# A two-block transformer kernel: second-query projections of two token tiles, and ten selection rounds, moved into the first attention steps of each layer of the second block

**Profile.** How to read it: one execution, slowest core, us unless ns; L and a number is a source line. 1 busy time by engine, 2 the same in 40 slices (tenths; PEclk the granted TensorE clock), 3 DMA queues, 4 the chain that set the end, 5 groups by cost and what they waited for, 6 DMA issues and landing times. The chain is left out here.

```text
span 1907.5 us, 23673 instructions
## 1 busy us (share of the span) xinstructions
PE 1803.3 (95%) x8741; PEld 1244.7 (65%) x8741; DVE 971.5 (51%) x1906; ACT 685.8 (36%) x1276; POOL 186.6 (10%) x274
## 2 busy tenths in 40 slices
PE   3999998998798999999999999999999999999997
PEld 1445674333335556778888888865668788888886
DVE  3699754522227876742222246669658232222565
ACT  2025732111112248532333335431683233332453
POOL 1100002111102530010000000025101000000000
PEclk8999999999999999999999999999999999999999
DMA  9254049999997000321333435450003123334453
GB/s 373 114 190 164 13 180 356 405 419 418 391 377 280 1 1 24 122 67 44 88 102 96 142 134 188 160 208 1 23 2 136 52 66 89 109 88 154 152 190 121
DMA packets 155547, 297.60 MB, mean 156 GB/s; under 512 B 11648, under 2 KB 108928, under 8 KB 142144
## 3 DMA queue, kind: packets, MB, share of 16 engines
q1 hardware_dynamic: 149984, 286.71, 41.4%
q0 software_dynamic: 5472, 9.70, 1.4%
HBM read 291.13 MB, written 15.20 MB: 161 GB/s over the span
## 5 line engine op out<-in xcount | busy, mean ns | idle before, releaser
L307 PE MATMUL bank<-ht_hi,gate_up_hi 128*128 128x512 f32 x704 | 273.9, 389 | 0.0
L309 PE MATMUL bank<-ht_hi,gate_up_lo 128*128 128x512 f32 x704 | 273.9, 389 | 0.0
L308 PE MATMUL bank<-ht_lo,gate_up_hi 128*128 128x512 f32 x704 | 273.9, 389 | 0.0
L2812 PE MATMUL bank<-arena 128*128 128x512 f32 (+3 forms) x640 | 188.5, 453 | 0.2
L2366 DVE TENSOR_TENSOR arena<-arena,bank 128x512 f32 (+1 forms) x44 | 30.3, 688 | 270.2 <-ACT arena L1490 270.2
L2812 PEld LDWEIGHTS bank<-arena 128*128 128x128 f32 x640 | 111.8, 191 | 73.0 <-issue 62.6
L2371 DVE TENSOR_TENSOR down_lo<-down_whole,down_hi 128x1024 fp32r<-128x1024 f32 x88 | 107.8, 1224 | 83.9 <-ACT product_hi L1499 83.7
L309 PEld LDWEIGHTS bank<-ht_hi,gate_up_lo 128*128 128x128 f32 x704 | 132.1, 188 | 27.6
L307 PEld LDWEIGHTS bank<-ht_hi,gate_up_hi 128*128 128x128 f32 x704 | 132.1, 188 | 27.4
L308 PEld LDWEIGHTS bank<-ht_lo,gate_up_hi 128*128 128x128 f32 x704 | 132.1, 188 | 27.3
L2360 DVE TENSOR_TENSOR gate_up_lo<-gate_up_whole,gate_up_hi 128x2048 fp32r<-128x2048 f32 x44 | 100.9, 2293 | 73.9 <-ACT gate_up_hi L1484 73.5
(11 more groups left out here) (407 smaller groups left out, 3051.3 us busy)
## 6 DMA issues: line engine op xcount, KB each, us to landing
gate_up_whole<-w_gu SPq DMA_DIRECT2D x88, 512.0 KB, 5.0
down_whole<-w_down SPq DMA_DIRECT2D x88, 512.0 KB, 3.3
arena<-w_down_e SPq DMA_DIRECT2D x33, 1024.0 KB, 16.1
arena<-w_gate_e SPq DMA_DIRECT2D x32, 1024.0 KB, 15.4
arena<-w_up_e SPq DMA_DIRECT2D x32, 1024.0 KB, 20.4
arena<-w_ada SPq DMA_DIRECT2D x5, 4096.0 KB, 21.5
arena<-w_in SPq DMA_DIRECT2D x4, 2048.0 KB, 17.0
w_o_whole<-w_o SPq DMA_DIRECT2D x2, 4096.0 KB, 15.4
```

What stands on the lines that cost most here:

```text
L307: pe.matmul(ps, xh, wh, start=start, stop=False)
L308: pe.matmul(ps, xh, wl, start=False, stop=False)
L309: return pe.matmul(ps, xl, wh, start=False, stop=stop)
L2812: ins = pe.matmul(ps[:, 0:b - a], HT[:, c, t * P:(t + 1) * P], w_in2[j][:, c], start=c == 0, stop=c == C8 - 1)
```

**Timings so far.**

| what | value |
|---|---|
| median of three runs | 1910.06 us |
| the profiled execution | 1909.27 us |
| its span | 1907.5 us |
| mean granted TensorE clock, share of full speed | 0.987 |
| PE busy | 1803.3 us, 95% |
| DVE busy | 971.5 us, 51% |
| ACT busy | 685.8 us, 36% |
| POOL busy | 186.6 us, 10% |
| HBM, read and written | 306 MB, 161 GB/s over the span |

**Computes.**

```python
h = x @ w_in
qa, ka, va, qb, kb, vb, qi, ki, wi = split(h)        # 512, 128, 128, 512, 64, 64, 256, 32, 8 columns
qa, ka, qb, kb, qi = (rope(t) for t in (qa, ka, qb, kb, qi))
oa = swa_sink_attention(qa, ka, va, sinks)           # 8 heads, window of 128 keys
# second attention, 8 heads on one shared key/value head:
idx_score = sum over 8 index heads of relu(qi . ki) * wi, causal
sel = top_k(idx_score, 128)                          # 128 keys for each query
ob = softmax(qb . kb / 8 over sel) @ vb
x = layer_norm(alpha * x + concat(oa, ob) @ w_o)
x = layer_norm(alpha * x + ffn(x) + ple(p_i, x))
```

**Change tried.** Of the projections behind the index scores, the two onto the second queries of tiles 2 and 3 are taken out (`AFTER_INDEX`). They stand in attention steps 0 to 5 now (`PARTS_AT`), three, three and two chunk products in a step, both in bank 7; `project` takes a range of chunks, and ACT copies a tile out in the step that ends it (2 and 5), behind that step's exponentials. The key projections of tiles 2 and 3 stand in steps 0 and 1 as before, by a table of their own (`KEYS_AT`), in bank 6 where it was bank 7. Ten selection rounds go from ahead of attention into the steps (`PICKS_B` 37 to 27): two in each of steps 0 to 5, one in 6, 7, 8, 9, 11, 12, 14, 15 and 17. DVE waits for POOL in step 8, ahead of `take_o(0)` (`SPREAD_FIRST`). The weights of the second queries stay in use for longer, so the probabilities (`Pr2`) and the turned probabilities (`PT2`), which lay over them, have another place.

```diff
--- before.py
+++ after.py
@@ -72,6 +72,7 @@
 UNITS = [(kind, t, h) for kind, t in [("a", t) for t in WINDOWED[:-1]] + [("b", t) for t in WINDOWED] + [("a", 0)] for h in range(8)]
 
 PAIRS = len(UNITS) // 2
+SPREAD_FIRST = 8
 SPREAD_AT = {4 * g + 7: g for g in range(PAIRS // 4)}
 KEYS_AFTER_SCORES, KEYS_AFTER_VALUES = {9: 10, 10: 12}, {8: 9, 9: 11, 10: 13}
 TAKEN = -3e38
@@ -90,8 +91,8 @@
 OUT_HIGH_AT, OUT_LOW_AT = 29, 30
 HIGH = {key: n + 1 for n, key in enumerate([*(("heads", g) for g in range(6)), ("out", 4), ("heads", 6), ("out", 5), ("out", 6), ("heads", 7),
                                             *(("out", m) for m in (7, *OUT_LAST))])}
-PICKS_IX, PICKS_B = 3, 37
-PICK_AT = [2, 3, 5, 6, 8, 9, 11, 12, 14, 15, 17]
+PICKS_IX, PICKS_B = 3, 27
+PICK_AT = [0, 0, 1, 1, 2, 2, 3, 3, 4, 4, 5, 5, 6, 7, 8, 9, 11, 12, 14, 15, 17]
 
 
 PLE_ORDER = [("pp", 0), ("x1T", 2), ("pp", 1), ("pp", 2), ("x1T", 3), ("pp", 3)]
@@ -104,7 +105,9 @@
 TILE_BANK = [0, 4, 2, 6]
 QUERIES_AHEAD = [(0, 1)]
 BETWEEN_INDEX = {1: [(1, 1)], 2: [(2, 1)]}
-AFTER_INDEX = [(3, 1), *((t, j) for j in (2, 3) for t in range(T))]
+AFTER_INDEX = [(3, 1), *((t, 2) for t in range(T)), (0, 3), (1, 3)]
+PARTS_AT = {0: [(2, 3, 0, 3)], 1: [(2, 3, 3, 6)], 2: [(2, 3, 6, C8)], 3: [(3, 3, 0, 3)], 4: [(3, 3, 3, 6)], 5: [(3, 3, 6, C8)]}
+KEYS_AT = {0: (2, 4), 1: (3, 4)}
 DOWN_STEPS = 2 * FC
 DOWN_RING = 3
 RESIDUAL_AT, CENTRE_AT, SCALE_AT = {1: 0, 5: 1}, {3: 0, 9: 1}, {7: 0, 11: 1}
@@ -270,8 +273,11 @@
         if i in SPREAD_AT:
             g = SPREAD_AT[i]
             b.take(("sums", g), bank=3 + parts(min(4 * g + 4, PAIRS - 1)))
-        if i < T - 2:
-            b.take(("in", i + 2, 4), bank=7)
+        for t, j, c0, c1 in PARTS_AT.get(i, []):
+            if c0 == 0:
+                b.take(("in", t, j), bank=7)
+        if i in KEYS_AT:
+            b.take(("in", *KEYS_AT[i]), bank=6)
         if 2 <= i < PAIRS + 2:
             for k in range(parts(i - 2)):
                 b.take(("pT", i - 2, k), bank=4 + (i % 2 if parts(i - 2) == 1 else k))
@@ -592,8 +598,6 @@
         for key in TURNED[3:]:
             turned[key] = at(o, S)
             o += S
-        Pr2 = at(o, 4, S)
-        PT2 = at(o + 4 * S, 3, S)
         assert o + 7 * S <= offB + C8 * sum(b - a for a, b in IN_CUTS[1:4])
         o_turned = o - offB
 
@@ -633,6 +637,9 @@
         dn_lo = [part("down_lo0", o + (DN_SLOTS + 1) * D, D), dn_lo1, dn_lo2]
         assert o + C8 * D <= ARENA, o + C8 * D
 
+        PT2 = at(o, 3, S)
+        Pr2 = at(o + 10 * S, 4, S)
+        assert 14 * S <= C8 * D
         for key in TURNED[:3]:
             turned[key] = at(o, S)
             o += S
@@ -1578,8 +1585,11 @@
                         ps = u2.read(act, ("s", kind, t, h), l)
                         u2.free(act.activation(Pr2[:, n % 4, 0:w], ps[:, 0:w], ACT.Exp, bias=nmx2[:, kk, t, h:h + 1],
                                                scale=-1.0, accum_out=ls2[:, kk, t, h:h + 1]), ("s", kind, t, h))
-                    if i < T - 2:
-                        take_in(i + 2, 4)
+                    for tile, j, _, c1 in PARTS_AT.get(i, []):
+                        if c1 == C8:
+                            take_in(tile, j)
+                    if i in KEYS_AT:
+                        take_in(*KEYS_AT[i])
                     if kind == "a" and h == 7:
                         y_sinkd.wait(act, l, WINDOWED.index(t) + 1)
                         y_sinke.inc(act.activation(es2[:, t], es2[:, t], ACT.Exp))
@@ -2321,9 +2331,10 @@
                     if i < PAIRS:
                         row_max(2 * i)
                         row_max(2 * i + 1)
-                    if i in PICK_AT:
-                        pick(PICKS_B + PICK_AT.index(i))
-                    if i == 5:
+                    for n, at_step in enumerate(PICK_AT):
+                        if at_step == i:
+                            pick(PICKS_B + n)
+                    if i == SPREAD_FIRST:
                         y_rotp.wait(dve, l, 4)
                     if i + 2 in SPREAD_AT:
                         invert(SPREAD_AT[i + 2])
@@ -2804,13 +2815,14 @@
                     for half in range(2):
                         turn2((kind, t, half), [X[:, t, c::C8] for c in range(4 * half, 4 * half + 4)])
 
-                def project(t, j):
+                def project(t, j, c0=0, c1=C8):
                     a, b = IN_CUTS[j]
                     pe.wait_ge(d_in2[j], 16 * (l + 1))
-                    ps = u2.begin(pe, ("in", t, j), l)
-                    for c in range(C8):
+                    ps = bank[b2.where["in", t, j][0]] if c0 else u2.begin(pe, ("in", t, j), l)
+                    for c in range(c0, c1):
                         ins = pe.matmul(ps[:, 0:b - a], HT[:, c, t * P:(t + 1) * P], w_in2[j][:, c], start=c == 0, stop=c == C8 - 1)
-                    u2.full(ins, ("in", t, j))
+                    if c1 == C8:
+                        u2.full(ins, ("in", t, j))
 
                 for kind, t in OPENING:
                     if kind == "xT":
@@ -2920,8 +2932,10 @@
                         turn_heads([TURNED[KEYS_AFTER_SCORES[i]]])
                     if i in SPREAD_AT:
                         spread_sums(SPREAD_AT[i])
-                    if i < T - 2:
-                        project(i + 2, 4)
+                    for t, j, c0, c1 in PARTS_AT.get(i, []):
+                        project(t, j, c0, c1)
+                    if i in KEYS_AT:
+                        project(*KEYS_AT[i])
                     if 2 <= i < PAIRS + 2:
                         turn_pair(i - 2)
                     if 3 <= i < PAIRS + 3:
```

**Effect.** New time over old: 1.0035, so close to no change.

The changed kernel takes 1914.51 us (median of six runs, 1912.76 to 1917.19) against 1908.89 for the kernel before (median of six runs too, among them the three known ahead of the prediction). The two medians differ by 5.62 us; the measured ratio is 1.0035, 95% interval 1.0025 to 1.0045, or +6.7 us (4.8 to 8.6). The prediction was 1915.3 and +5.2. The profiled execution took 1917.19 us, its span 1915.4.

What follows compares the result with a forecast made beforehand. PE was taken to set when attention begins, DVE the pace from step 2 to `take_o(0)`, and after the change POOL to end last: +2.6 us a layer, +5.2 on 1910.06, so 1915.3 us; range 1909.9 to 1919.5.

Steps and rivals of the forecast that it cites:

- In front of attention: Before the first scores: two projections leave PE, -13.74 us, and a wait for bank 0's copy adds +0.43; scores at 676.99.
- POOL last: Ahead of `take_o(0)`: POOL's turning of tile 3 and the shared key ends at 713.65, giving 714.5, +2.6 us a layer.
- bank 7's stall: In step 3, PE waits 1.5 us for ACT to copy tile 2's finished projection out of bank 7.
- DVE alone: Steps up to `take_o(0)`: DVE's added rounds by themselves would end it at 713.44, +1.55 us a layer.
- Rival 1: At `take_o(0)`: POOL isn't last, DVE's sum decides, +1.55 us a layer, 1913.2 us in all; chance 0.27.
- A step that missed: In attention steps 2 to 8: row maxima would stand behind DVE's own rounds, waiting 0.22 us, and not on PE.
- the two chains: Ahead of `take_o(0)`: POOL's turning, giving 714.5, and DVE's own rounds, giving 713.44.
- The clock: After the key turns: half-speed stretch of PE taken as unchanged, though up to 1.65 us a layer could be gained or lost.
- Rival 2: POOL's turning: slowed by row maxima from 7.76 to 9.5 us, +1.75 more a layer, 1918.8 us in all; chance 0.13.
- Rival 3: Attention steps: they run at PE's pace, ending at 709.3 against 712.03, -2.8 us a layer, 1904.5 in all; chance 0.10.
- The sum: Whole kernel: 2.6 us a layer over two layers, +5.2 us on the median 1910.06, giving 1915.3.

Runs made afterwards that it cites:

- filled_alone: The change with five rounds put back ahead of the scores, the other sixteen only where PE has products or sums; ratio 1.0042 to the kernel before.
- copy_first: The change with ACT's copy of a finished second-query projection moved ahead of the step's two exponentials; ratio 1.0023 to the kernel before.
- rounds_alone: The kernel before with only the ten rounds moved into the steps, both projections staying ahead of the scores; ratio 1.0114 to the kernel before.
- rounds_in_idle: The kernel before with five rounds out of steps 2 to 8: three into VectorE's idle time before the scores, two into steps 0 and 1; ratio 0.9961.
- idle_plus_one: rounds_in_idle with one round moved from step 9 back to step 8, ahead of `take_o(0)`; ratio 0.9983 to the kernel before.

**Why the prediction came out as it did.**

- **In front of attention**: -13.74 and +0.43 were predicted, -13.31; measured 13.23 earlier, with 0.45 of wait for bank 0.
- **POOL last**: predicted for the change: bank 7's stall 1.5 us (measured 1.53), tile 3's copy handed to POOL at 705.8 (708.26 - 2.11 = 706.15), POOL done at 713.65 (716.09 - 2.11 = 713.98), `take_o(0)` at 714.5, +2.6 (714.76, +2.87). filled_alone and copy_first show that this was the cause: with VectorE ready 2.7 us earlier (filled_alone) it moved by 0.04, with 0.91 off the bank's stall and the copies earlier (copy_first) by 0.95.
- **DVE alone**, +1.55: copy_first, with the stall down to 0.62, shows it at +1.92. Rival 1 fell, since ACT's order puts POOL 0.4 us behind VectorE.
- **A step that missed**: row maxima of steps 2 to 8 were said to stand behind VectorE's own rounds. In step 2 they wait 1.91 us for PE, as the working itself had it (its 688.26 is PE's pace in steps 0 and 1). In steps 4 and 5 they wait 0.27 and 0.62 for PE, and no more in copy_first: the stall on bank 7 reaches VectorE too. So in the change VectorE alone would have ended `take_o(0)` near 714.36, +2.47 and not +1.55, and the two chains, 1.06 us apart in the working (714.5 and 713.44), end 0.40 apart.
- **The clock**: taken as no change. In the sum that held, but by luck: `take_o(0)` is 2.87 late in both layers, the first lost 2.38, 0.49 less, the second 3.44, 0.57 more, and the two cancel to 5.82. Between `take_o(0)` and the next `take_o`, 14.27 us where the clock stays up, the first layer takes 15.14 with one half-speed stretch and the second 16.08 with one twice as long. The first lacks as much clock as before, but a later wait of PE on ACT is shorter, 0.39 where it was 0.93; that the slower work hides in this wait is argued. Timeline of PE, that wait before and after:

```profile
718.58 0.63 PE L2800 MATMUL bank<-arena 128*128 128x128 f32 x4 [0.93 <-ACT arena L1465]
```

```profile
723.09 0.63 PE L2811 MATMUL bank<-arena 128*128 128x128 f32 x4 [0.39 <-ACT arena L1472]
```

Table of stretches of PE after, the start and end of half speed in each layer, to set against the earlier trace rows:

```profile
718.00:719.00 1.00, 0.90 (x7) 0.56 0.00 0
...
721.00:722.00 1.00, 1.00 (x9) 0.73 0.00 0
1373.00:1374.00 1.00, 0.00 (x0) 0.74 0.00 0
1374.00:1375.00 1.00, 0.84 (x4) 0.50 0.00 0
...
1380.00:1381.00 1.00, 1.00 (x6) 0.85 0.00 0
```

- **Rival 2**, POOL slowed beside row maxima, fell: 2.80 and 1.43 us at 694.80, with the row maxima of step 3 beside the first 0.9 us of it, and 2.79 and 1.41 at 708.26, as fast as before. The row at 684.96 isn't what the prediction took it for: VectorE's last round ended at 685.63, so it had rounds beside its first 0.67 us alone. The tile ahead of it in the kernel before, with rounds beside all of it, is as fast (2.80 at 678.10). The Trainium skill's rule (page "SBUF — State Buffer", section "SBUF: two separate sides") that GpSimd is shut out while a VectorE instruction with two SBUF inputs runs spoke against this rival, and the trace agrees for row maxima, which have one.
- **Rival 3**, steps at PE's pace, 709.3: not what the change does, as rounds_alone shows most sharply. But its number is close to where PE's work alone ends: rounds_in_idle reaches 709.19 without moving a projection.
- **The sum**: +5.2 predicted, 5.82 in the two layers of the profiled pair, 5.62 between the medians, 6.7 (4.8 to 8.6) by the ratio. The 0.6 between the first two is `take_o(0)`, 0.27 a layer, POOL's late start above all (706.15 against 705.8). 5.82 and 5.62 both lie within the ratio's interval.

**What to carry to other kernels.**

Moving work between stages can pay where the engine that gives it up is the last in one stage and has room in the other. Here PE had little room: of the 3.20 us that it idled in the steps, 2.17 lay ahead of the turn, behind `take_o(0)`, and the moved products put a bank, a copy behind exponentials and POOL's turning into a row ahead of that same `take_o(0)`. Before moving a bottleneck's work, fill the idle time of the engine that it will wait for: five VectorE rounds taken from where it was late to where it had time were worth 7.4 us (4.8 to 9.9). And where two chains end within half a microsecond, relieve each alone and then both: the wait named in the profile was the right one, yet relieving it alone won 0.95 us before the next chain decided, relieving the other alone won nothing, and both together, with the key turned first, 4.23.

**What was not expected of the hardware.**

At the turns of the second keys the half-speed stretches came in two lengths: some 3.4 us, 1.7 us lost, or twice that. Where PE had idled 0.64 or 0.66 us there was none, in both layers of two kernels; after 2.17 or 2.18 us there was a short one, in both layers of before and idle_plus_one; after 2.97 to 3.97 us one layer of each of five kernels had a short one and the other a long one. Which layer has the longer one isn't the same from kernel to kernel, each kernel has a single profiled execution, and no run here tells what decides it. In rounds_alone, where PE waited again and again in steps 4 to 8 (0.70 to 2.54 us at a time), the loss was 6.8 us in each layer.
